# Moving three sets of on-chip buffers by 64 to 192 bytes in a decoder-layer kernel

## The diff under test

No instruction, wait or transfer is changed, only where buffers lie. In the stack of kept buffers, `rstd` (72 bytes a partition), `gains` (8) and a new pad of 64 bytes now come ahead of `keep_a_hi`, `keep_a_lo`, `keep_w_hi` and `keep_w_lo`; in the first stage its own `gains` (64 bytes) goes from ahead of `x_t` to behind the panels. In the last stage pair 1 of the operands comes first, and a pad of 192 bytes follows it, ahead of pair 0, `u`, `z`, the panels and all the rest.

```diff
--- before.py
+++ after.py
@@ -178,7 +178,6 @@
         def sem(what):
             return nc.alloc_semaphore(f"ctx_{what}")
 
-        gains = sb("gains", [P, 2, KT])
         x_t = sb("x_t", [P, 2, KT, P])
         x_in = keep["y"]
         a_hi = [keep["a_hi"], sb("a_hi", [P, KT, RING * P - OWN], F32R)]
@@ -187,6 +186,7 @@
         w_lo0 = sb("w_lo0", [P, 2, HK, BANK], F32R)
         w_hi = [[w_hi0[:, 0], w_hi0[:, 1]], [keep["w_hi"][:], sb("w_hi1", [P, HK, BANK], F32R)[:]]]
         w_lo = [[w_lo0[:, 0], w_lo0[:, 1]], [keep["w_lo"][:], sb("w_lo1", [P, HK, BANK], F32R)[:]]]
+        gains = sb("gains", [P, 2, KT])
         sumsq = sb("sumsq", [P, N])
         mean = sb("mean", [P, N])
         root = sb("root", [P, N])
@@ -1871,8 +1871,13 @@
         x = sb("x", [P, OWN_TILES, D])
         xg = sb("xg", [P, OWN_TILES, D])
         g_rep = sb("g_rep", [P, 2, D])
-        a_hi = [sb(f"a_hi{s}", [P, KT, OWN], F32R) for s in range(2)]
-        a_lo = [sb(f"a_lo{s}", [P, KT, OWN], F32R) for s in range(2)]
+        a_hi, a_lo = [None, None], [None, None]
+        for s in (1, 0):
+            a_hi[s] = sb(f"a_hi{s}", [P, KT, OWN], F32R)
+            a_lo[s] = sb(f"a_lo{s}", [P, KT, OWN], F32R)
+            if s == 1:
+
+                sb("pad", [P, 48])
         u_hi = sb("u_hi", [P, KT, OWN], F32R)
         u_lo = sb("u_lo", [P, KT, OWN], F32R)
         z = sb("z", [P, 2, OWN])
@@ -2630,12 +2635,13 @@
             keep["ig"] = mixing.enter_context(nc.sbuf_tensor("keep_ig", [P, OWN_TILES, 2 * HGW], F32))
             keep["state"] = mixing.enter_context(nc.sbuf_tensor("keep_state", [P, HH, P], F32))
             keep["plain_out"] = mixing.enter_context(nc.sbuf_tensor("keep_plain_out", [P, 2, BANK], F32))
+            keep["rstd"] = mixing.enter_context(nc.sbuf_tensor("keep_rstd", [P, TILES + MEM_TILES], F32))
+            keep["gains"] = mixing.enter_context(nc.sbuf_tensor("keep_gains", [P, 2], F32))
+            mixing.enter_context(nc.sbuf_tensor("keep_pad", [P, 16], F32))
             keep["a_hi"] = mixing.enter_context(nc.sbuf_tensor("keep_a_hi", [P, KT, OWN], F32R))
             keep["a_lo"] = mixing.enter_context(nc.sbuf_tensor("keep_a_lo", [P, KT, OWN], F32R))
             keep["w_hi"] = mixing.enter_context(nc.sbuf_tensor("keep_w_hi", [P, HK, BANK], F32R))
             keep["w_lo"] = mixing.enter_context(nc.sbuf_tensor("keep_w_lo", [P, HK, BANK], F32R))
-            keep["rstd"] = mixing.enter_context(nc.sbuf_tensor("keep_rstd", [P, TILES + MEM_TILES], F32))
-            keep["gains"] = mixing.enter_context(nc.sbuf_tensor("keep_gains", [P, 2], F32))
             keep["y"] = y
             project_context(nc, io, keep, ident, raw, ahead)
             mix(nc, io, keep, ident, raw, ahead)
```

## What the kernel has to compute

```python
h = rms_norm(x, norm1_g)
z = h @ w_in                                  # 1024 -> 3 * 512 + 4 * 512
qa, ka, va, qh, fh, ih, gh = jnp.split(z, cuts, axis=-1)
ya = mixture of three dilated sliding-window attentions (qa, ka, va)
yh = rms_norm(hgrn2_recurrence(qh, fh, ih)) * silu(gh)
x = x + jnp.concatenate([ya, yh], -1) @ w_out
h = rms_norm(x, norm2_g); mn = rms_norm(mem, mem_norm_g)
x = x + cross_attention(h @ w_mq, mn @ w_mkv) @ w_mo
h = rms_norm(x, norm3_g)
x = x + jnp.square(jax.nn.relu(h @ w_ff1)) @ w_ff2    # 1024 -> 4096 -> 1024
```

## The kernel as it stood

| what | value |
|---|---|
| time, three runs | 907.65, 909.65, 925.09 us; median 909.65 |
| span of the profiled execution, slowest core | 908.4 us (cores 899.5 to 908.4) |
| TensorE matmul busy | 843.4 us, 93% of the span, x4570 |
| VectorE, ScalarE busy | 527.9 us (58%), 446.7 us (49%) |
| chain that ended last | PE 25%, DVE 3%, DMA 2%, ACT 1% |
| mean granted TensorE clock, slowest core | 0.972 |
| first stage, 512-wide matmuls at L769 | tokens own: x208 three times with `ctx_w`, x64 three times with `keep_w`; tokens of `ctx_a`: x200 three times with `ctx_w`, x56 three times with `keep_w` |
| first stage, 256-wide matmuls at L769 | x48 three times with `ctx_w`, x16 three times with `keep_w` |
| last stage, 256-wide matmuls at L2476 (w_ff1) | x240 three times into `acc`, x16 three times into `total` |
| last stage, 512-wide matmuls | L2476 x96 three times (w_out, w_mq, w_mo, a third each); L2499 x128 three times (w_ff2) |

### Profiler output for the unedited kernel

The page is one execution under the profiler, slowest core; times in us unless marked ns, Lnnn a source line. Parts: engine busy times, 40 slices in busy tenths (PEclk is TensorE's granted clock), DMA queues, the critical chain, the costliest instruction groups (busy, mean ns, idle before and its releaser), DMA issues. The chain is left out here.

```text
span 908.4 us, 12429 instructions; the slowest of 8 cores (899.5 to 908.4 us)
## 1 busy us (share of the span) xinstructions
PE 843.4 (93%) x4570; PEld 704.9 (78%) x4570; DVE 527.9 (58%) x946; ACT 446.7 (49%) x757; POOL 71.0 (8%) x89
## 2 busy tenths in 40 slices
PE   3899998999999999999888899969798999999998
PEld 2688976888888888888777666767676898989896
DVE  4684656526663477535465588466564674646463
ACT  3465346346554666553255454653463364535350
POOL 0000100003000111100233052010000000000000
PEclk9899999999999999999999799988999999999999
DMA  6866255363535433224376485858542255555551
GB/s 201 275 211 224 99 196 178 117 209 139 185 113 172 178 130 135 79 74 139 101 214 173 116 250 182 141 188 290 171 140 93 82 201 227 185 187 186 185 185 47
DMA packets 43499, 149.85 MB, mean 165 GB/s; under 512 B 9904, under 2 KB 10288, under 8 KB 33328
## 3 DMA queue, kind: packets, MB, share of 16 engines
q1 hardware_dynamic: 37392, 138.05, 47.1%
q10 hardware_dynamic: 6048, 11.01, 3.2%
HBM read 135.90 MB, written 13.14 MB: 164 GB/s over the span
## 5 line engine op out<-in xcount | busy, mean ns | idle before, releaser
L2188 DVE TENSOR_TENSOR fin_w_lo<-raw,fin_w_hi 128x2048 fp32r<-128x2048 f32 x42 | 95.8, 2291 | 62.2 <-ACT fin_w_hi L2102 62.2
L2102 ACT ACTIVATE fin_w_hi<-raw 128x2048 fp32r<-128x2048 f32 x42 | 79.9, 1909 | 45.2 <-PE fin_total L2499 29.3
L769 PE MATMUL ctx_acc<-ctx_w_hi,keep_a_hi 128*128 128x512 f32 x208 | 84.4, 406 | 15.0 <-DVE ctx_w_lo L620 12.2
L602 DVE TENSOR_TENSOR ctx_w_lo<-raw,ctx_w_hi 128x2048 fp32r<-128x2048 f32 x27 | 61.8, 2290 | 54.9 <-ACT ctx_w_hi L461 54.9
L769 PE MATMUL ctx_acc<-ctx_w_hi,keep_a_lo 128*128 128x512 f32 x208 | 83.7, 402 | 0.0
L769 PE MATMUL ctx_acc<-ctx_w_lo,keep_a_hi 128*128 128x512 f32 x208 | 83.6, 402 | 0.0
L769 PE MATMUL ctx_acc<-ctx_w_hi,ctx_a_hi 128*128 128x512 f32 x200 | 78.8, 394 | 3.1 <-DVE ctx_a_lo L593 3.1
L769 PE MATMUL ctx_acc<-ctx_w_hi,ctx_a_lo 128*128 128x512 f32 x200 | 78.8, 394 | 0.0
L769 PE MATMUL ctx_acc<-ctx_w_lo,ctx_a_hi 128*128 128x512 f32 x200 | 78.6, 393 | 0.0
L2476 PE MATMUL fin_acc<-fin_a_hi,fin_w_hi 128*128 128x256 f32 x240 | 68.0, 283 | 0.6 <-ACT fin_z L2166 0.6
L2476 PE MATMUL fin_acc<-fin_a_hi,fin_w_lo 128*128 128x256 f32 x240 | 67.9, 283 | 0.0
(11 more groups left out here) (312 smaller groups left out, 2017.2 us busy)
## 6 DMA issues: line engine op xcount, KB each, us to landing
raw<-in_w_in SPq DMA_DIRECT2D x36, 1024.0 KB, 6.0
raw<-in_w_ff SPq DMA_DIRECT2D x32, 1024.0 KB, 5.5
ctx_x_t<-in_x_t SPq DMA_DIRECT2D x16, 512.0 KB, 7.4
keep_y<-in_x_rows SPq DMA_DIRECT2D x16, 512.0 KB, 7.6
mix_m_w_raw<-in_w_mkv SPq DMA_DIRECT2D x14, 512.0 KB, 5.5
raw<-k_rows SPq DMA_DIRECT2D x23, 256.0 KB, 3.9
mix_v<-v_rows SPq DMA_DIRECT2D x20, 256.0 KB, 4.5
k_rows<-ctx_normed_out ACTq DMA_DIRECT2D x16, 256.0 KB, 2.3
```

Of the source, the lines that this page charges most:

```text
L602: dve.tensor_tensor(w_lo[c % 2][half], raw[:, half], w_hi[c % 2][half].bitcast(F32), ALU.subtract).then_inc(w_ready[half], 1)
L769: mm = pe.matmul(out, left, right, start=(k == 0 and j == 0), stop=(k == KT - 1 and j == 2))
L2102: act.activation(w_hi[:, c % 2, half], raw[:, half], ACT.Copy).then_inc(w_hi_ready[half], 1)
L2188: dve.tensor_tensor(w_lo[:, c % 2, half], raw[:, half], w_hi[:, c % 2, half].bitcast(F32), ALU.subtract).then_inc(w_ready[half], 1)
```

## A guess before measuring

The prediction took TensorE to bound the kernel where the change acts. The first stage's 2.6 us and the last stage's 4.8 us make 7.4 us less; from about 908.7 us it predicted 901.5 us, range 898.5 to 907.

## Measured

Faster: a run takes 0.67% less time than it did.

The changed kernel took 904.0 us (median of five runs, 902.55 to 905.99); the kernel before, run beside it, took 911.06 us (median of five, 907.65 to 927.54). One die was at times slower than the other in the runs of before; with those runs left out the ratio is 0.9933, with a 95% interval from 0.9916 to 0.9951. That is about 6.1 us less than the 909.65 us of before (909.65 times 0.0067). It is a clear gain, and under 2%. The profiled execution had a span of 900.6 us on its slowest core, where before it was 908.4 us.

The account below looks back on a forecast made before the run.

Parts of the forecast that it names:

- TensorE sets the end, so nanoseconds per matmul arrive in full: First stage and MLP: TensorE busy for most slices, VectorE and ScalarE at 58% and 49%, so nearly all gain shows.
- Level pairs are fast at 512 columns and slow at 256, mixed ones the other way round: First stage: level 390 and 391 ns, mixed 394 and 395 at 512 columns; mixed 276, level 282 at 256.
- The reason given for 256 columns: 256-column matmuls: loading the weights sets the pace, with mixed pairs at 276 ns and level at 282.
- The first stage gives 2.6 us: All pairs become level: 624 matmuls gain 2.8 us, 168 gain 0.7 us, 144 of 256 columns lose 0.9 us.
- the gain of a mixed pair, 4.5 ns: First stage, 624 mixed matmuls of own tiles by stage panels: each gains about 4.5 ns, 2.8 us together.
- w_ff1 gains 7 ns, 5.4 us: Last stage: w_ff1 becomes mixed the way that took 276 ns; 768 matmuls gain 7 ns, 5.4 us.
- w_mq loses 0.6 us: Last stage: w_mq becomes mixed the slow way; 96 matmuls lose 6 ns, 0.6 us.
- w_out, w_mo and w_ff2 stay level: Last stage: these operands move together with their panels and stay at 389 ns.
- the strongest way to the other side: Another property, such as the loaded block's home, counts: w_ff1 stays 283 ns, w_ff2 goes to 395, about 912 us; no chance given.
- The total: Whole kernel: 7.4 us less in all, to 901.5 us, with chance 0.95 for within 2%.
- its 4.8: Last stage: 4.8 us less, from w_ff1's gain of 5.4 us and w_mq's loss of 0.6 us.

## Looking back

### Why the prediction was right in its direction and total, and wrong in its split

**The main cause.** A matmul's operand that moves through and its loaded block cost time by how their addresses lie to each other. Of the 6.1 us that the kernel gained, the first stage gave about 4.5 and the MLP 1.4. In the first stage the core's own token operands and the held half panel lay 192 bytes off the stage's buffers, in terms of multiples of 256 bytes. Where the stage's panels moved through own tiles with that distance, a 512-column matmul followed the last one after 233.4 ns, and after 226.8 with the distance gone. TensorE is busy there almost without a break. These 624 matmuls give 4.1 us (624 times 6.6 ns); the 168 of the held panel by other tokens give 0.6 us (from 230.8 to 227.5 ns); the 144 of 256 columns took back 1.0 us (from 113.3 to 120.0 ns). The 600 of stage panels by other tokens give 0.8 us (from 228.1 to 226.7 ns), though nothing changed between their own two operands: they were slow for some nine matmuls behind a mixed half panel. Together that is 4.5 us. With only the first stage's buffers moved, the stage took 427.2 and 427.4 us in the mean of the cores against 431.2 before. With the kept buffers left at their new homes and only the distance put back, 394 ns, 276 ns and 233.3 ns came back, and 431.0 us on the six cores with a mean granted clock of 0.971 or more. So the cause is shown to be the distance, not a home. The Trainium skill, in "SBUF — State Buffer", section "Who interferes with whom", gives TensorE two read ports, one for the moving operand and one for the weight load, as independent. The paces here (233.3 against 226.8 ns, with only the distance changed) show that the two operands' addresses do act together; the measurement decides, and it doesn't say whether the ports or something behind them is the reason.

**TensorE sets the end, so nanoseconds per matmul arrive in full: right.** VectorE's and ScalarE's busy time did not change, and the stage times moved by what the distances between starts say.

**Level pairs are fast at 512 columns and slow at 256, mixed ones the other way round: right as a pattern.** In the first stage 395 became 389, and 276 became 283. "Level" was stated as two operands at the same distance from a multiple of 512 bytes (all other pairs are "mixed"), which is narrower than the runs want: stage buffers 256 bytes off the kept ones took 389 and 283 ns as well. The reason given for 256 columns, that loading the weights sets the pace there, no run shows. The level paces speak against it: 226.7 less 120.0 ns is 106.7 ns for 256 columns more, one column a cycle at 2.4 GHz, which leaves the same 13.3 ns on top at either width (an estimate from these two paces).

**The first stage gives 2.6 us: right in kind, too small.** It gave 3.8 to 4.7. The term that was mis-sized is the gain of a mixed pair, 4.5 ns by the means of the records. Records of 390 ns overlap when starts are 227 ns apart, so their length is not the cost. The starts moved by 6.6 ns. The 0.8 us of level pairs behind mixed ones were not in the sum at all.

**w_ff1 gains 7 ns, 5.4 us: this step failed.** It assumed that the same 192 bytes would give the 276 ns of the first stage's 256-column matmuls. They gave 279, and from start to start 120.2 ns became 118.1 over the whole of w_ff1: 768 times 2.1 ns is 1.6 us, and the MLP took 1.4 us less (180.0 to 178.6 with the whole change, 178.5 with only the last stage's buffers moved). Why the same distance gave 113.3 ns in one stage and 118.1 in the other is not settled. The sizes of the buffers put the moving and the loaded operand of both stages at the same places within 1024 bytes, so neither the direction of the distance nor a home within 1024 bytes tells the two apart. With the panels of the last stage 64 bytes off its operands, both paces came up in one execution, 114.0 ns on six cores and 117.5 on two, so the distance alone doesn't fix the pace of 256-column matmuls; what does was not found.

**w_mq loses 0.6 us: right in kind, a little too large.** From start to start its 96 matmuls of 512 columns went from 229.0 to 233.2 ns, which is 0.4 us. The stage times can't show it: the stretch that holds w_mq scatters by more between kernels (107.3 to 109.8).

**w_out, w_mo and w_ff2 stay level: right.** w_ff2 kept 389 ns. When only its panels were 192 bytes on and its other operand back at its home of before, it went to 394 ns and the MLP from 178.6 to 181.0 us, though both homes had taken 389 ns in other kernels. This also answers the strongest way to the other side, that a buffer's own home counts.

**The total.** The forecast was 7.4 us less, and about 6.1 were measured. The two errors had opposite signs: the first stage gave some 1 to 2 us more than its term of 2.6, the last stage some 3.5 us less than its 4.8. That the total came so near is in part luck.

### What to carry to other kernels

Where TensorE is the limit and its matmuls run back to back, the address of the moving operand against that of the loaded block, taken within 256 bytes, is worth a look: 192 bytes apart cost 3% of the pace at 512 columns (233.4 against 226.8 ns) and gave 2% to 6% at 256 (118.1 and 113.3 against 120). Note which operand lies further on: where the loaded one did (the held panel through other tokens), 192 bytes cost only half as much, 230.8 against 227.5 ns. Within 256 bytes that is a moving operand 64 bytes on, and w_ff2 with its moving panels 64 bytes on took 229 ns; no run tested the direction by itself. A small buffer put between large ones is enough to set or spoil it. Price such a change by the distance from start to start over many matmuls in a row, not by the length of a record, and per stage over all cores: the five times of the kernel before alone ran from 907.65 to 927.54 us, more than the effect.

### What the runs showed of the hardware that was not expected

- The Trainium skill, in "TensorE: Matmul & The Clock Gate", section "Back-to-back issue gap", puts the isolated gap at the full clock at N / 2.4 + 2.5 ns, which makes 215.8 ns at 512 columns and 109.2 at 256 (an estimate by that page). The same section of the Trainium skill says that a stream of weight loads and matmuls runs faster than this at 512 columns. The stream here, of fp32r operands at a granted clock of 1.00, ran slower, at 226.7 and 120.0 ns in level pairs, and the measurement decides; the nearest that any pair came at 256 columns was 113.3.
- The effect has the opposite sign at the two widths, 6.6 ns more at 512 columns and 6.7 ns less at 256 for the same pairs of buffers in the same stage. Between the two widths the buffers also swap their parts, the one that moves and the one that is loaded. That is not the reason for the sign: with the last stage's panels 64 bytes on from its operands, which within 256 bytes is the reverse direction at either width, 512 columns were slower again (229 against 227 ns) and 256 faster (114.0 on six cores and 117.5 on two, against 120.2).
- With the mixed pairs present, level pairs of stage panels by other tokens ran at 228.1 ns from start to start, and at 226.7 once all were level, though their buffers had not moved. That is 0.8 us over 600 matmuls. The loss lies in the first nine distances behind a half panel of mixed pairs, 230 ns in the mean; from there on it is 226.7 in both kernels. Its reason was not looked for.
